# Near part of dilated attention in five score groups a tile instead of six, and the division's store and read-back as two later steps

## The chip, the cores and the metric

One Trainium2 chip, 8 cores. The program runs on all of them at once, each core on half of one batch's query blocks, and no core sends anything to another. The metric is the device time of one execution in microseconds, which the slowest core sets. A core has five engines that run their own instruction queues beside each other: TensorE (PE), VectorE (DVE), ScalarE (ACT), GpSimd (POOL) and SyncE (SP). Semaphores order them. DMA transfers are issued by SyncE and GpSimd.

## The reference, cut to what matters

One decoder layer over x of 4 by 4096 by 1024: RMSNorm, one input projection, two groups of 8 attention heads, an output projection with residual, and a squared-ReLU feed-forward. Head group B is dense causal attention. Head group A, which the change touches, attends along three dilated branches, and the branch outputs are combined by their softmax denominators, which comes to one softmax over all keys of the three branches, with their multiplicity:

```python
DILATED_BRANCHES = ((128, 1), (512, 4), (2048, 16))

def dilated_attention(q, k, v, rel_bias):
    # query t attends, in branch (w,d), to keys t - d*j for j = 0..w/d (causal)
    ...
            logits = jnp.einsum('bqhd,bqkhd->bhqk', qi, kg).astype(jnp.float32) * scale
            logits = logits + bias[None, :, None, :]
            logits = jnp.where(valid[None, None], logits, -jnp.inf)
            m = jnp.max(logits, axis=-1, keepdims=True)
            p = jnp.exp(logits - m)
            den = jnp.sum(p, axis=-1, keepdims=True)
            o = jnp.einsum('bhqk,bqkhd->bhqd', p, vg.astype(jnp.float32)) / den
    ...
        w = jnp.stack(ss) * jnp.exp(m_all - jnp.max(m_all, axis=0, keepdims=True))
        out = jnp.sum(w * jnp.stack(os_), axis=0) / jnp.sum(w, axis=0)
```

The first two branches reach at most 512 positions back: four blocks of 128.

## The kernel before

**Stages.** A core owns 16 of the 32 query blocks of a batch, every second one, and computes keys and values of all 32. Stage 1 is the projections. Stage 2 is attention, in tiles in this order: eight dense heads for the first eight own query blocks (`b`, M = 0), then for each of four pairs p of dilated heads four far tiles (`f`) and four near tiles (`n`, M = 0 to 3), and then eight dense heads for the other eight query blocks (`b`, M = 1). Stage 3 is the output projection and the feed-forward.

**Groups.** A tile is cut into score groups ("units"). Each group is a step S on TensorE (scores into a pair of PSUM banks, 1024 columns wide), a step E on ScalarE (exponential into one of six buffers `pb3`), and a step PV on TensorE (values times exponentials into another pair of banks). The near and far scores take turns between two pairs of banks (`SPA`), a dense head's between three (`SPB`).

**A near tile** is four query blocks (columns i = 0 to 3 of 128) of two heads (512 columns each). The far branch's long offsets are the far tiles' work; the near tile does all keys up to four blocks back. Own key blocks lie 0, 2 and 4 blocks behind the own query blocks, the other core's 1 and 3. `units_near(M)` lists its groups as `(slot, parts)`, a part being (key block, first and last query column). S puts a bias in front with a matmul by the identity, from a table `TT3` with 12 slots of 128 columns, read from `slot + first column` on; then each part's score matmuls add to it (L856 bias, L861 scores). Slots 0 to 5 hold the biases of distances 0, 2, 4, 0, 2, 4, slot 6 holds `UNSEEN` (−16384), and slots 7 to 11 hold distances 1, 3, 1, 3, 1. So the first group is key block 0 against all four query columns with biases 0, 2, 4 and `UNSEEN`, and the sixth is key block 3 against column 3 alone. PV runs one matmul for each part and head (L896).

**The order of the steps.** `order_attention` writes one order for all engines; each engine runs, in that order, those steps that are its own. Iteration k adds S of group k+2, E of group k and PV of group k−3 (lag 3). `O.later(n, fn)` puts a step at the end of an iteration, n groups on. `bring(tile, step)` puts steps ahead of a tile's first S (those whose name begins with l six groups later): `tn` (VectorE builds a pair's near bias tables, L1299), `tp` (GpSimd turns a pair's keys), `lp` (GpSimd loads pieces of the next pair), `lb` (SyncE loads a dense head), and `w` (GpSimd, L1540: waits for the last near PV, then loads half of w_o for the first two heads, and a piece of w_ff1).

**The division.** With a near tile's last PV these steps are added, d counting near tiles from 0 to 15:

- `oc`: VectorE (L1354) adds far and near part into `osb[d % 3]` (L1367), after `fm` of tile d−3: `q.wait_ge(fm_done, 2 * (d - NOSB + 1))`. This frees the PSUM pair of the values for the tile after next. SyncE copies the row of denominators into `den` (L1715).
- `rc`, 5 groups later: VectorE takes the reciprocals (L1375), waiting for that copy; SyncE stores them to DRAM (L1719), waits for the store, and reads them back as 64 equal rows (L1722).
- `fm`, 14 groups later: GpSimd multiplies (L1509, two instructions), waiting for the read-back.

Far tiles have one copy out of PSUM on VectorE each (`of`, L1335). GpSimd's and VectorE's queues run in order, so a step that waits holds everything behind it.

Of the kernel before, what the change touches and what calls it, by code (L numbers as in the profile page):

```python
# [29 lines left out]
UNSEEN = -16384.0  # L30
# [244 lines left out]
def units_near(M):  # L275

    out = []
    for slot, parts in ((3, ((0, 0, 0, 4),)), (2, ((1, 0, 1, 4), (-2, 0, 0, 1))),  # L280
                        (1, ((2, 0, 2, 4), (-1, 0, 0, 2))), (7, ((0, 1, 0, 2), (2, 1, 2, 4))),
                        (8, ((1, 1, 1, 3), (3, 1, 3, 4), (-1, 1, 0, 1))), (0, ((3, 0, 3, 4),))):
        parts = [(block(4 * M + i, other), i0, i1) for i, other, i0, i1 in parts if 4 * M + i >= 0]
        out.append((min(v[1] for v in parts), slot, parts))
    return out
# [16 lines left out]
def order_attention(O, tiles, lag):  # L302


    groups = []
    for kind, load, M, h, units in tiles:
        f = O.nth("f")
        for k, unit in enumerate(units):
            groups.append((kind, load, M, h, f, unit, k == 0, k == len(units) - 1))
    last_use = {}  # L310
    free_for = {}
    out_of = {}
    turns = {"b": 0, "n": 0, "f": 0}
    fi = {}
    for kind, load, M, h, f, unit, first, last in groups:
        if first:
            fi[f] = O.nth("fb" if kind == "b" else "fa")

    def turn_back(end):
        t = O.nth("tq")  # L320
        p = 3 if end else SPB[turns["b"] % len(SPB)]
        turns["b"] += 1
        ready = last_use.get(p)
        last_use[p] = ("t", t + 1)
        O.add("tq", t, p, ready)
        O.later(1 if end else 2, lambda: O.add("tc", t, p))

    def score(k):
        kind, load, M, h, f, unit, first, last = groups[k]
        if first:  # L330
            for what in before.get((kind, load, M), ()):
                if what[0][0] == "l":
                    O.later(6, lambda what=what: O.add(*what))
                else:
                    O.add(*what)
        banks = SPB if kind == "b" else SPA
        p = banks[turns[kind] % len(banks)]
        turns[kind] += 1
        ready = last_use.get(p)
        last_use[p] = ("e", k + 1)  # L340
        out_of[k] = p
        O.add("S", kind, k, load, M, h, unit, first, p, ready)

    def value(k):
        kind, load, M, h, f, unit, first, last = groups[k]
        if first:
            p = 2 if kind == "b" else 3 - f % 2
            free_for[f] = (p, last_use.get(p))
            last_use[p] = ("q", 2 * fi[f] + 2) if kind == "b" else ("o", fi[f] + 1)
        p, ready = free_for[f]  # L350
        if kind != "f" or last:
            O.add("PV", kind, k, load, M, h, f, unit, first, last, p, ready)
        if kind == "b" and (last or unit[0] == lo_last[M]):
            O.add("oq", fi[f], int(last), k, p)
        if last and kind == "b":
            end = k == len(groups) - 1
            if h % 2:
                O.later(1 if end else 3, lambda: turn_back(end))
        elif last and kind == "f":
            O.add("of", fi[f], k, p, M)  # L360
        elif last:
            d = O.nth("d")
            O.add("oc", fi[f], k, p, M, d)
            O.later(5, lambda: O.add("rc", d))
            O.later(14, lambda: O.add("fm", d, M, h))

    score(0)
    score(1)
    for k in range(len(groups) + lag):
        if k + 2 < len(groups):  # L370
            score(k + 2)
        if k < len(groups):
            kind, load, M, h, f, unit, first, last = groups[k]
            O.add("E", kind, k, h, unit, out_of[k])
            if kind == "b" and unit[2]:
                O.add("mb", k, O.nth("mb"), unit)
        if k >= lag:
            value(k - lag)
        O.turn()
# [65 lines left out]
def build_program():  # L445
# [39 lines left out]
    O = Order()  # L485
# [12 lines left out]
    with contextlib.ExitStack() as es:  # L498
# [145 lines left out]
        pb3 = [r3(A.b16(1024), 512) for _ in range(6)]  # L644
# [186 lines left out]
        def pe_a(q, e):  # L831
# [4 lines left out]
            for t in plan_a:  # L836
                k = t[0]
# [48 lines left out]
                elif k == "PV":  # L886
                    _, kind, g, load, M, h, f, unit, first, last, p, ready = t
                    if kind == "f" or first and kind == "n":
                        pair_ready(q, ready)
                    ot = pairs[p]  # L890
                    if kind == "n":
                        q.wait_ge(e_done, g + 1)
                        q.wait_ge(lv_in[load % 2], 32 * (load // 2 + 1))
                        for n, i0, i1 in unit[2]:
                            for hd in range(2):
                                mm = e.matmul(ot[:, hd * 512 + i0 * 128:hd * 512 + i1 * 128],  # L896
                                              lhsT=wide(PA[load % 2]["V"][:, n, hd * 65:(hd + 1) * 65]),
                                              rhs=pb3[g % 6][:, hd, i0 * 128:i1 * 128], start=first, stop=last)
                        mm.then_inc(pv_done, 1)
                    elif kind == "f":  # L900
                        q.wait_ge(e_done, g + 1)
                        for j in range(4):
                            for half, c0 in FAR:
                                for hd in range(2):
                                    mm = e.matmul(ot[:, hd * 512 + j * 128 + c0:hd * 512 + (j + 1) * 128],
                                                  lhsT=wide(PA[load % 2]["VF"][:, half, 4 * M + j, hd * 65:(hd + 1) * 65]),
                                                  rhs=pb3[(g - 1 + half) % 6][:, hd, j * 128 + c0:(j + 1) * 128],
                                                  start=half == 0, stop=half == 1)
                        mm.then_inc(pv_done, 2)
                    else:  # L910
                        q.wait_ge(e_done, g + 1)
                        n, i0, _ = unit
                        if unit[2]:
                            q.wait_ge(mb_done, mask_of[g] + 1)
                        pf = pb3[g % 6].rearrange("p a b -> p (a b)")
                        for i in range(i0, 8):
                            if first and i % 4 == 0:
                                if ready and ready[0] == "q":
                                    q.wait_ge(oq_done, ready[1] - 1 + i // 4)
                                else:  # L920
                                    pair_ready(q, ready)
                            mm = e.matmul(ot[:, i * 128:i * 128 + 65], lhsT=pf[:, i * 128:(i + 1) * 128],  # L922
                                          rhs=head_buf(load)["V"][:, n, :], start=first and i % 4 == 0,
                                          stop=last or (i < 4 and n == lo_last[M]))
                        mm.then_inc(pv_done, 1)
                elif k == "tq":
                    _, t, p, ready = t
                    pair_ready(q, ready)
                    q.wait_ge(oq_done, 4 * t + 4)
                    pst = ps[2 * p].bitcast(BF16)  # L930
                    for i in range(8):
                        mm = e.transpose(pst[:, i * 128:(i + 1) * 128], obq3[t % 2][:, i, :], ident)
                    mm.then_inc(tq_full, 1)
                else:
                    pe_c(q, e, t)
# [359 lines left out]
        def dve_a(q, e):  # L1295
            q.wait_ge(qb_out, 64)
            for t in plan_a:
                k = t[0]
                if k == "tn":  # L1299
# [15 lines left out]
                    for slot, d0, n in ((0, 0, 3), (7, 1, 2)):  # L1315
                        e.tensor_copy(out=T[:, slot * 128:(slot + n) * 128].rearrange("p (d r a) -> p d r a", r=16, a=8),
                                      in_=near[:, d0:d0 + 2 * n - 1:2]).then_inc(tn_tmp, 1)
                    e.memset(T[:, 768:896], UNSEEN)
                    q.wait_ge(tn_tmp, n0 + 2)
                    e.tensor_copy(out=T[:, 384:768], in_=T[:, 0:384])  # L1320
                    e.tensor_copy(out=T[:, 1408:1536], in_=T[:, 896:1024])
                    e.tensor_copy(out=T[:, 1152:1408], in_=T[:, 896:1152]).then_inc(tn_done, 1)
                elif k == "mb":
# [374 lines left out]
        def sp_a(q, e):  # L1698
            for t in plan_a:
# [16 lines left out]
                elif k == "rc":  # L1716
                    d = t[1]
                    q.wait_ge(rc_done, d + 1)
                    e.dma_start(out=rd_d[d].rearrange("(p c) -> p c", c=8), in_=rcp[d % 2]).then_inc(rd_out, 16)  # L1719
                    q.wait_ge(rd_out, 16 * (d + 1))  # L1720
                    q.wait_ge(fm_done, 2 * (d - 1))
                    e.dma_start(out=rbc[d % 2], in_=bass.AP(rd_d.tensor, d * 1024, [[0, 64], [1, 1024]])).then_inc(rb_bc[d % 2], 16)  # L1722
# [212 lines left out]
```

## Time and profile before

| | |
|---|---|
| device time, median of 3 runs | 1436.16 us (1435.45 to 1438.24) |
| device time of the profiled execution | 1436.58 us |
| its span on the slowest core (core 1) | 1434.9 us |
| spans of the cores, 0 to 7 | 1424.1, 1434.9, 1431.0, 1424.7, 1425.8, 1421.0, 1426.5, 1434.4 us |
| mean granted TensorE clock of the cores | 0.975 to 0.984 |
| TensorE matmul busy | 1247.4 us, 87% of the span |
| ScalarE busy | 742.1 us, 52% |
| VectorE, GpSimd busy | 490.3 and 244.6 us |

The span is the time from the first to the last instruction of a core; the device time has 1.68 us more. In the profile's rows an engine's instruction stands with its line, its output and input, their sizes, the count, its busy time and the idle time ahead of it with what ended that. A granted clock of 1.00 is TensorE's full clock.

### The profile page before, as it was taken

Reading aid. Unit: us, or ns where it says so; the run is one execution under the profiler, and the core shown is the slowest. Engines: PE = TensorE matmul, PEld = TensorE weight load, DVE = VectorE, ACT = ScalarE, POOL = GpSimd, SP = SyncE. Lnnn points to the kernel's source line nnn. Section 1 sums busy time; section 2 is a strip of 40 time slices with the busy share of each in tenths; the row PEclk is TensorE's granted clock in tenths of the full one; section 3 lists DMA queues with packets and bytes.
Section 4 is the critical chain, followed back from the end, with each engine's and each line's share of the span. In section 5 each row is a group of like instructions: output and inputs, shape, how many; then the busy total and the mean of one; then the engine's idle time right before and its main releaser. Section 6 shows DMA issues by size and latency. Waiting matters only on the chain.

```text
span 1434.9 us, 26486 instructions; the slowest of 8 cores (1421.0 to 1434.9 us)
## 1 busy us (share of the span) xinstructions
PE 1247.4 (87%) x8920; PEld 640.2 (45%) x8920; DVE 490.3 (34%) x916; ACT 742.1 (52%) x1357; POOL 244.6 (17%) x294
## 2 busy tenths in 40 slices
PE   2878888888986778889888888898999999999998
PEld 1334444444443544444455555454444444444444
DVE  6535445544552342442111111265311411411320
ACT  3545656656566886666799999633301300310310
POOL 4151151152261201533130000032000000000000
PEclk9999999999999899999999999999999999999999
DMA  9973844736359920333679513189612002002001
GB/s 199 176 109 100 148 92 126 146 75 122 64 101 149 284 59 17 125 123 80 128 127 185 109 44 132 44 253 234 118 44 74 1 30 89 0 30 80 9 30 59
DMA packets 106755, 147.54 MB, mean 103 GB/s; under 512 B 35389, under 2 KB 79421, under 8 KB 105856
## 3 DMA queue, kind: packets, MB, share of 16 engines
q1 hardware_dynamic: 77296, 104.90, 30.6%
q0 software_dynamic: 29328, 40.96, 15.9%
q8 instruction: 75, 1.23, 0.4%
q14 instruction: 56, 0.46, 0.1%
HBM read 126.00 MB, written 45.89 MB: 120 GB/s over the span
## 4 chain that ended last, share of the span: by engine, by line
PE 66%; ACT 16%; issue 7%; DVE 5%; DMA 3%; SPq 1%; ACTq 0%; another core or an unknown queue 0%; POOL 0%; DVEq 0%; POOLq 0%
PE pp L971 15%; PE pp L981 15%; ACT arena L1110 10%; PE pp L883 5%; PE pp L951 4%; PE pp L734 4%; PE pp L720 4%; PE pp L742 3%; PE pp L922 2%; PE pp L856 2%; PE pp L896 2%; PE pp L806 2%; PE pp L861 1%; PE pp L701 1%; ACT arena L1024 1%
## 5 line engine op out<-in xcount | busy, mean ns | idle before, releaser
L1110 ACT ACTIVATE arena<-pp,arena 128x1024 bf16<-128x1024 f32 (+7 forms) x384 | 294.7, 929 | 18.9 <-PE pp L883 11.1
L1136 ACT ACTIVATE arena<-pp 128x512 f32<-128x512 f32 x128 | 76.5, 598 | 314.8 <-PE pp L971 313.1
L883 PE MATMUL pp<-arena 128*128 128x512 bf16 (+3 forms) x640 | 181.9, 354 | 49.1 <-ACT arena L1110 37.0
L971 PE MATMUL pp<-arena 128*128 128x512 bf16 x1024 | 222.9, 380 | 0.0
L981 PE MATMUL pp<-arena 128*128 128x512 bf16 x1024 | 221.7, 379 | 0.0
L971 PEld LDWEIGHTS pp<-arena 128*128 128x128 bf16 x1024 | 100.5, 98 | 121.6 <-issue 1.7
L981 PEld LDWEIGHTS pp<-arena 128*128 128x128 bf16 x1024 | 100.2, 98 | 120.8
L922 PEld LDWEIGHTS pp<-arena 128*128 128x128 bf16 x2176 | 115.8, 100 | 73.1 <-issue 23.4
L922 PE MATMUL pp<-arena 128*128 128x65 bf16 x2176 | 134.0, 197 | 14.9 <-DVE arena L1367 5.7
L1408 DVE TENSOR_TENSOR arena<-arena 128x512 bf16<-128x512 f32 x128 | 88.7, 693 | 136.0 <-ACT arena L1136 136.0
L720 PE MATMUL pp<-arena 128*128 128x512 bf16 x384 | 94.9, 396 | 13.9 <-DVE arena L1240 5.6
L1101 ACT ACTIVATE arena<-pp 128x1024 bf16<-128x1024 f32 (+2 forms) x96 | 82.5, 881 | 36.2 <-PE pp L861 25.3
L1328 DVE TENSOR_TENSOR arena<-arena 128x128 bf16<-128x128 bf16 x128 | 30.7, 242 | 199.2 <-ACT arena L1110 199.1
L1415 DVE TENSOR_TENSOR arena<-pp,arena 128x512 f32<-128x512 f32 x32 | 22.1, 692 | 195.9 <-PE pp L981 195.9
L883 PEld LDWEIGHTS pp<-arena 128*128 128x128 bf16 x640 | 46.6, 98 | 84.4 <-issue 77.7
L1442 POOL TENSOR_SCALAR arena<-arena 128x1024 bf16<-128x1024 f32 x32 | 36.1, 1128 | 185.2 <-ACT arena L1013 185.2
L720 PEld LDWEIGHTS pp<-arena 128*128 128x128 bf16 x384 | 37.9, 101 | 60.6 <-issue 24.2
L734 PE MATMUL pp<-arena 128*128 128x512 bf16 x256 | 64.9, 406 | 0.0
L1221 DVE SCALAR_TENSOR_TENSOR arena<-pp,arena 128x512 bf16<-128x512 f32 x48 | 35.9, 747 | 81.8 <-ACT arena L1028 81.8
L1509 POOL TENSOR_TENSOR arena<-arena 64x512 bf16<-64x512 f32 x32 | 40.6, 1270 | 106.1 <-DMA arena<-rd_d 103.8
L951 PE MATMUL pp<-arena 128*128 128x512 bf16 x256 | 57.4, 379 | 0.0
L1570 POOL TENSOR_SCALAR arena<-arena 128x1024 bf16<-128x1024 f32 x16 | 17.9, 1116 | 230.3 <-ACT arena L1128 230.3
(159 smaller groups left out, 1485.0 us busy)
## 6 DMA issues: line engine op xcount, KB each, us to landing
arena<-xr SPq DMA_DIRECT2D x48, 512.0 KB, 7.9
arena<-w_ff POOLq DMA_DIRECT2D x16, 1024.0 KB, 25.8
h_d<-arena SPq DMA_DIRECT2D x16, 512.0 KB, 9.0
arena<-h_d SPq DMA_DIRECT2D x16, 512.0 KB, 3.6
out<-arena SPq DMA_DIRECT2D x16, 512.0 KB, 2.6
vf_d<-arena SPq DMA_DIRECT2D x128, 32.5 KB, 5.8
va_d<-arena SPq DMA_DIRECT2D x8, 520.0 KB, 10.4
vb_d<-arena SPq DMA_DIRECT2D x8, 520.0 KB, 12.5
```

What stands on the lines that cost most here:

```text
L720: mm = e.matmul(ps[b], lhsT=W[:, kk, ft * 128:(ft + 1) * 128], rhs=xnT3[s % 2][:, kk, :], start=(kk == 0), stop=(kk == 7))
L734: mm = e.matmul(ps[b], lhsT=xnT3[s % 2][:, kk, j * 128:(j + 1) * 128], rhs=Wva3[:, kk, :], start=(kk == 0), stop=(kk == 7))
L742: mm = e.matmul(ps[b], lhsT=Wcq3[:, kk, ft * 128:(ft + 1) * 128], rhs=xnT3[0][:, kk, :], start=(kk == 0), stop=(kk == 7))
L883: mm = e.matmul(pairs[p][:, lo * 128:hi * 128], lhsT=P["K"][:, n * 128:(n + 1) * 128], rhs=P["Q"][:, lo * 128:hi * 128], start=True, stop= ...
L922: mm = e.matmul(ot[:, i * 128:i * 128 + 65], lhsT=pf[:, i * 128:(i + 1) * 128], rhs=head_buf(load)["V"][:, n, :], start=first and i % 4 == ...
L951: mm = e.matmul(ps[b], lhsT=mixed, rhs=Wo3[:, f, half * 512:(half + 1) * 512], start=(f == 0), stop=(f == 7))
L971: mm = e.matmul(ps[b], lhsT=W13[:, kk, f * 128:(f + 1) * 128], rhs=hnT4[:, c, kk, :], start=(kk == 0), stop=(kk == 7))
L981: mm = e.matmul(ps[b], lhsT=hid3[:, f, j * 128:(j + 1) * 128], rhs=w2_rows(f)[:, half * 512:(half + 1) * 512], start=(f == 0), stop=(f == 31))
L1101: e.activation(out=pb3[g % 6][:, :, cols], in_=r3(pairs[p], 512)[:, :, cols], func=AF.Exp, scale=SCALE_A).then_inc(e_done, 1)
L1110: e.activation(out=pf[:, i0 * 128:1024], in_=pairs[p][:, i0 * 128:1024], func=AF.Exp, scale=rkB3[:, n, h:h + 1]).then_inc(e_done, 1)
L1136: e.activation(out=rl[n % 2], in_=ps[b], func=AF.Relu).then_inc(free[b], 1)
L1408: e.tensor_tensor(out=hid3[:, f, :], in0=rl[n % 2], in1=rl[n % 2], op=ALU.mult).then_inc(hid_done, 1)
```

## The change

The sixth group's part (key block 3, query column 3) moves into the first group, in place of the fourth column there, whose bias was `UNSEEN`; the first group becomes key block 0 for columns 0 to 2 and key block 3 for column 3. Table slot 6 becomes a copy of the distance 0 slot. The start and stop flags of the value matmuls follow the first and last part of a group, since the tile's first group has two parts now. The division's reciprocal and store (`rc`) move from 5 to 7 groups behind the tile's last PV, and the read-back becomes a step of its own (`rb`) 10 groups behind it, with the two waits that stood ahead of it.

```diff
@@ units_near
-    for slot, parts in ((3, ((0, 0, 0, 4),)), (2, ((1, 0, 1, 4), (-2, 0, 0, 1))),
+    for slot, parts in ((3, ((0, 0, 0, 3), (3, 0, 3, 4))), (2, ((1, 0, 1, 4), (-2, 0, 0, 1))),
                         (1, ((2, 0, 2, 4), (-1, 0, 0, 2))), (7, ((0, 1, 0, 2), (2, 1, 2, 4))),
-                        (8, ((1, 1, 1, 3), (3, 1, 3, 4), (-1, 1, 0, 1))), (0, ((3, 0, 3, 4),))):
+                        (8, ((1, 1, 1, 3), (3, 1, 3, 4), (-1, 1, 0, 1)))):
@@ order_attention
             O.add("oc", fi[f], k, p, M, d)
-            O.later(5, lambda: O.add("rc", d))
+            O.later(7, lambda: O.add("rc", d))
+            O.later(10, lambda: O.add("rb", d))
             O.later(14, lambda: O.add("fm", d, M, h))
@@ pe_a, PV of a near group
-                                              rhs=pb3[g % 6][:, hd, i0 * 128:i1 * 128], start=first, stop=last)
+                                              rhs=pb3[g % 6][:, hd, i0 * 128:i1 * 128],
+                                              start=first and n == unit[2][0][0],
+                                              stop=last and n == unit[2][-1][0])
@@ dve_a, step tn
-                    e.memset(T[:, 768:896], UNSEEN)
                     q.wait_ge(tn_tmp, n0 + 2)
                     e.tensor_copy(out=T[:, 384:768], in_=T[:, 0:384])
+                    e.tensor_copy(out=T[:, 768:896], in_=T[:, 0:128])
@@ sp_a
                     q.wait_ge(rc_done, d + 1)
                     e.dma_start(out=rd_d[d].rearrange("(p c) -> p c", c=8), in_=rcp[d % 2]).then_inc(rd_out, 16)
+                elif k == "rb":
+                    d = t[1]
                     q.wait_ge(rd_out, 16 * (d + 1))
                     q.wait_ge(fm_done, 2 * (d - 1))
                     e.dma_start(out=rbc[d % 2], in_=bass.AP(rd_d.tensor, d * 1024, [[0, 64], [1, 1024]])).then_inc(rb_bc[d % 2], 16)
```

## Rows read from the trace of the kernel before

**Rows 1.** Span and mean granted TensorE clock of two cores.

```profile
core 1: 1434.9 us, clock 0.976
...
core 7: 1434.4 us, clock 0.976
```

**Rows 2.** Windows of core 1: length, busy PE, PEld, DVE, ACT, POOL, clock, DMA, GB/s.

```profile
620.70:660.20 39.50, 35.14 (x357) 17.13 (x358) 15.38 (x34) 26.09 (x33) 18.34 (x19) 1.00 0.38 123
706.00:710.00 4.00, 1.06 (x10) 0.72 (x11) 1.49 (x3) 0.00 (x0) 2.52 (x2) 0.61 1.04 149
```

**Rows 3.** Timeline of core 1, TensorE, one near tile: start, us, instruction [idle before].

```profile
605.83 0.59 PE L856 MATMUL pp<-arena 128*128 128x512 bf16 x2 [0.22 <-ACT arena L1101]
606.35 0.39 PE L861 MATMUL pp<-arena 64*128 64x512 bf16 x2
...
607.12 0.59 PE L856 MATMUL pp<-arena 128*128 128x512 bf16 x2
607.65 0.39 PE L861 MATMUL pp<-arena 64*128 64x384 bf16 x4
...
608.42 0.59 PE L856 MATMUL pp<-arena 128*128 128x512 bf16 x2
...
611.88 0.28 PE L896 MATMUL pp<-arena 128*128 128x128 bf16 x2
612.00 0.28 PE L856 MATMUL pp<-arena 128*128 128x128 bf16 x2
...
612.37 0.60 PE L896 MATMUL pp<-arena 128*128 128x512 bf16 x2
613.27 0.59 PE L856 MATMUL pp<-arena 128*128 128x512 bf16 x2 [0.30 <-ACT arena L1101]
```

**Rows 4.** Timeline of core 1, ScalarE, the same near tile.

```profile
608.20 1.02 ACT L1101 ACTIVATE arena<-pp 128x1024 bf16<-128x1024 f32 x1 [0.28 <-PE pp L861]
...
610.80 1.02 ACT L1101 ACTIVATE arena<-pp 128x1024 bf16<-128x1024 f32 x1 [0.28 <-PE pp L861]
612.11 1.30 ACT L1101 ACTIVATE arena<-pp 128x1024 bf16<-128x1024 f32 x2 [0.28 <-PE pp L861]
```

**Rows 5.** Waits of TensorE, 541 to 720 us, core 1, then core 7.

```profile
PE pp L896 <- DVE arena L1335: 2.5, 2, 1.4
...
PE pp L896 <- DVE arena L1335: 1.1, 2, 0.6
```

**Rows 6.** Timeline of core 1, all engines, end of the last near tile.

```profile
702.54 0.28 PE L896 MATMUL pp<-arena 128*128 128x128 bf16 x2
...
702.73 0.53 SPq L1715 DMA_DIRECT2D arena<-arena  x1
703.38 0.95 POOL L1545 DMA_DIRECT2D arena<-w_o  x1 [2.65 <-PE pp L896]
...
707.51 1.28 DVE L1367 TENSOR_TENSOR arena<-pp,arena 65x512 f32<-65x512 f32 x2
...
708.94 0.49 PE L922 MATMUL pp<-arena 128*128 128x65 bf16 x6 [5.70 <-DVE arena L1367]
```

**Rows 7.** Timeline of core 7, all engines, the same place.

```profile
702.65 0.95 POOL L1545 DMA_DIRECT2D arena<-w_o  x1 [3.42 <-PE pp L896]
...
704.57 2.66 POOL L1509 TENSOR_TENSOR arena<-arena 64x512 bf16<-64x512 f32 x2
...
706.38 0.59 PE L922 MATMUL pp<-arena 128*128 128x65 bf16 x8 [3.87 <-DVE arena L1367]
```

**Rows 8.** Timeline of core 1, VectorE, between the pairs 1 and 2.

```profile
636.34 0.20 DVE L1375 RECIPROCAL arena<-arena 128x8 f32<-128x8 f32 x1 [3.71 <-DMA arena<-arena]
636.51 2.28 DVE L1335 COPY arena<-pp 65x896 f32<-65x896 f32 x2
```

**Rows 9.** Transfers of core 1 from issue to landing: store (L1719), then read-back (L1722).

```profile
DMA to landing us min/median/max: 1.4/1.6/6.9
...
DMA to landing us min/median/max: 3.4/3.5/5.8
```

## Prediction

> **What bounds the kernel now.** I read the spans of the cores first, then the stage that the diff touches by windows, then that stage engine by engine in order of time, and last the queue orders in the code. In the spans two cores set the time, core 1 with 1434.9 and core 7 with 1434.4 us [rows 1]; the profiled execution took 1436.58 us, 1.68 more than the longest span and 0.42 more than the median of the runs, 1436.16. All sums below are made against these spans, and the last step subtracts 0.42.
>
> In the window of head pair 2 TensorE is busy 35.14 of 39.50 us at full clock and ScalarE 26.09 [rows 2], so TensorE sets the pace there. The tile in order of time shows how: its bias, score and value matmuls come without a gap, one group every 1.30 us (607.12 to 608.42), and the tile's whole length is 7.44 us (605.83 to 613.27) [rows 3]. Six groups of 1.30 would be 7.8; the tile is shorter because its sixth group (key block 3, query block 3 alone) is small, and it still holds the tile's one gap: the next tile's first bias matmul waits 0.30 us on ScalarE [rows 3]. ScalarE waits 0.28 for TensorE ahead of each exponential of 1.02 [rows 4]. Two places in the stretch stop TensorE for the division: the first near tile of a pair waits for a far copy (2.5 us in two waits on core 1, 1.1 on core 7) [rows 5], and the first dense head behind the last near tile waits 5.70 us on core 1 and 3.87 on core 7 for the last near tile's add [rows 6, 7].
>
> **The change part by part.** *Six groups to five.* Removed per tile: a bias matmul, a score matmul and a value matmul of 128 columns for each of two heads, one exponential of 128 by 2 columns. Kept work is cut differently: the first group's score and value run as 384+128 instead of 512 columns per head. Rows with both cuts exist: two score matmuls of 512 columns and four of 384 and 128 both take 0.39, and groups with four or six matmuls keep the 1.30 period [rows 3], so the new cut costs nothing, nor do the flags, which add no instruction. What the sixth group costs now: 0.37 us of bias and score (612.00 to 612.37), 0.12 of value (611.88 to 612.00), and the gap that follows, 0.45 by difference. The new tile is five groups of 1.30, 6.50 us, if the gap goes too: 7.44 − 6.50 = 0.94. It should go: the gap's cause is that the next tile's first score goes into the bank that the long fifth exponential empties (612.11 to 613.13; the matmul starts 0.13 later at 613.27). Without the small group that score takes the other bank, emptied at 611.83 (610.80 + 1.02, by the period), and the one after it comes 1.30 later, when the fifth is over. With two banks a bank is asked for again 2.60 us after its score began; bias and score, exponential and the two hand-overs take 608.20 − 607.12 + 1.02 + 0.13 = 2.23 [rows 3, 4], so TensorE stays ahead by 0.37. Sixteen tiles give 15.0 us. Bounds: 7.8 (16 × 0.49, the gap stays) to 15.0, as 1.30 is the group's own time on TensorE. The 16 removed exponentials are hidden already.
>
> At this point a rule of the Trainium skill stands against the row. "TensorE: Matmul & The Clock Gate", section "Back-to-back issue gap", gives a lone warm matmul its columns over 2.4 GHz plus 2.5 ns; six removed of 128 columns are then 0.33 us a tile, and the sum would lose only 5.4 us here instead of 15.0. The trace disagrees with that as a price of the group (0.94), because a wait hangs on it.
>
> *Table.* A memset of one slot becomes a copy of one slot on VectorE, 8 times; an instruction for an instruction on 128 columns. VectorE's own waits (3.71 us in one) hide it, and the reader is a whole pair away: nothing. Without that cover it is at most the shortest row of VectorE, 0.20 each, 1.6 in all [rows 8].
>
> *Reciprocal step `rc` from 5 to 7 groups after a tile's add `oc`.* On VectorE it used to stand between the second and third far copy of the next pair. There the reciprocal waited 3.71 us for the denominators' transfer, and the third and fourth copy ran only behind it (636.34, then 636.51) [rows 8]; the first near tile's value matmuls waited for the third copy. At 7 the third copy (6 groups after `oc`) comes ahead of `rc`, and the fourth is asked for five groups later. So the wait of 2.5 us on core 1, 1.1 on core 7 goes [rows 5]. Bounds 0 to these. What is late next is `rc` itself, and behind it store and read-back, for which nothing waits soon.
>
> *Store and read-back as two steps, 7 and 10.* Within a run of near tiles the new order on SyncE is denominators d+1, store d, read-back d, denominators d+2: with five groups a tile, `oc` of the next tile comes at 5, ahead of 7. Nothing is issued between a store and its read-back, so the split in itself hides nothing there; what it does is that the next denominators no longer queue behind a read-back. That queue is what made the last add late: on core 1 the denominators of tile 14 were issued at 702.73, and the add of tile 15 could start only at 707.51 behind tile 14's reciprocal [rows 6].
>
> *What the shorter tile does to the queue orders.* The multiply `fm` stays 14 groups after `oc`; 14 was 2.3 tiles and is 2.8. `oc` of tile d waits for `fm` of tile d−3 (three buffers `osb`), which was 18 groups behind `oc` of d−3 and is 15 now. Within pairs 0 to 2 that is still enough (rival 3). At the end of pair 3 another step comes between. Count groups from the first of tile 12 as G. Before: `oc` 12 is put in the order at iteration G+8, `fm` 12 at the end of G+21; the first dense head begins with group G+24, which is scored at G+22, and its weight step `w` (w_o and the first w_ff1 piece, on GpSimd's queue, waiting for the last near value) is put there: behind `fm` 12. After: `oc` 12 at G+7, `fm` 12 at the end of G+20; the dense head begins with G+20, scored at G+18: `w` stands ahead of `fm` 12. So GpSimd first waits for tile 15's last value, issues two loads, then multiplies tile 12, and only then may `oc` 15 start, and behind that the first dense value. Also behind `w`: `fm` 13 to 15 and the later weights, for which nothing waits soon; behind `oc` 15 on VectorE: `rc` 14, likewise. Core 7 shows this very sequence with `fm` 13: w_o at 702.65, the multiply 704.57 to 707.23, that is 4.58 us [rows 7]; then the add takes 1.28 and TensorE starts 0.15 later (708.94 against 707.51 + 1.28) [rows 6]. Sum: the restart comes 4.58 + 1.28 + 0.15 + 0.04 = 6.05 us after w_o begins, and w_o begins 0.33 later, since the last value step is a 0.45 one instead of 0.12. Before, the restart came 3.73 after w_o on core 7 and 5.56 on core 1 [rows 6, 7]. So the old wait goes and a new one costs 2.65 us more on core 7, 0.8 on core 1. Bounds: −2.4 on core 7 (nothing but the add in the way, rival 1) to +3.7 (with the largest landings [rows 9] the read-back of tile 12 is there 21.1 us behind that tile's add, by the steps of rival 3, about 1 us after both loads are issued; an estimate).
>
> *Clock.* Behind the 5.70 us wait the granted clock on core 1 was 0.61 in 706 to 710, between the levels 2.4 and 1.2 GHz [rows 2]; core 7 now waits as long, so I add 0.5 there, 0.2 on core 1 (bounds 0 to 1.6, four us at 0.61).
>
> *Sum.* Core 7: 1434.4 − 15.0 − 1.1 + 2.65 + 0.5 = 1421.4. Core 1: 1434.9 − 15.0 − 2.5 + 0.8 + 0.2 = 1418.4. Core 7 is slowest: 1421.4 + 1.7 − 0.4 = 1422.7.
>
> **The rivals.** *1: the last wait goes.* If the multiply of tile 12 is not held behind `w`, the last add starts with the last value and the restart comes about 1.3 us after w_o. For it: that is what moving `rc` and the read-back frees. Against it: the order counted above. Core 7: 1434.4 − 15.0 − 1.1 − 2.4 − 0.5 = 1415.4, time 1416.7.
>
> *2: only the matmuls go, the gap stays.* Without a short group ScalarE never catches up, and TensorE waits once a tile. For it: the one gap of a tile is a wait for ScalarE [rows 3]. Against it: 0.37 us of slack. Saved 7.8: 1434.4 − 7.8 − 1.1 + 2.65 + 0.5 = 1428.7, time 1430.0. With the price of the Trainium skill's section named above it would be 1432.4.
>
> *3: slower, through `fm` 4p ahead of `oc` 4p+3.* Place: VectorE in pairs 0 to 2. Let `oc` 4p start at 0. The next add ends at 7.8, the store is issued behind the next denominators (0.53) at 8.4, lands in 1.6, the read-back in 3.5 [rows 9], two multiplies take 2.66: 16.2. `oc` 4p+3 is due at 19.5, and the second far tile's value needs it four groups later, some 1.02 each by an exponential, so the multiply may end as late as 22.2: 6.0 us to spare. The largest landings, 6.9 and 5.8 [rows 9], add 7.6 and would cost 1.6 a pair. To undo the 13 us, store and read-back would have to take 15.5 together; beyond that the time passes 1436. For it: store and read-back of two tiles a pair now fall into the burst of GpSimd's loads for the next pair (the denominators that met it kept VectorE waiting 3.71 us [rows 8]). "DMA: Bandwidth & Descriptors", section "Issuing engines are not separate DMA queues", of the Trainium skill says these share the same 16 engines. Against it: no such landing in 16.
>
> **How the numbers follow.** The forecast 0.62, its own range 1418 to 1427 from the clock, the far-copy wait and 2 us in the last wait; rival 1 0.12; rival 2 0.14; rival 3 0.05; mixtures of 2 and 3 that end near the old time 0.07. About 0.2% (2.9 us) is what a measurement of this kernel can tell from no change: faster is below 1433.3. Faster 0.90, same 0.05, slower 0.05. The range that leaves out at most 2 in 10 goes from below rival 1, 1415, to above rival 2, 1431.
>
> **What would show it.** Right: near tiles 6.50 us long without a wait on ScalarE at their start; no wait of near values on a far copy; on GpSimd w_o and w_ff ahead of the multiply of tile 12, and TensorE's wait on the last add 6 us or more on every core. Wrong: tiles of 6.8 or more; a short last wait (rival 1); near or far values waiting on the add in pairs 0 to 2 (rival 3).

## The result and the profile after

The changed kernel takes 0.9899 of the time before (95% interval 0.988 to 0.9919): 1421.25 to 1425.9 us, against 1435.45 to 1439.97 us, median 1438.75, of the kernel before on the same chip. Here and below, executions in which the cores of a whole die ran slower at a lower clock are left out. The forecast was 1422.7. The profiled execution took 1425.9 us. In the changed kernel the lines named in the prediction stand one to five further down: bias L857, scores L862, near values L897, far bias L870, dense scores L884, dense values L925, the add `oc` L1370, reciprocal L1378, far copy L1338, `fm` L1512, w_o L1548, store L1722, read-back L1727.

Spans and clocks, answering to [rows 1]. In this execution neither of the two cores that set the time before sets it; core 4 does.

```profile
core 1: 1416.1 us, clock 0.980
...
core 4: 1424.3 us, clock 0.971
...
core 7: 1413.5 us, clock 0.979
```

One near tile of core 7 on TensorE, bias matmuls only, from its first group to that of the next tile; answers to [rows 3].

```profile
629.22 0.59 PE L857 MATMUL pp<-arena 128*128 128x512 bf16 x2
...
630.52 0.59 PE L857 MATMUL pp<-arena 128*128 128x512 bf16 x2
...
631.82 0.59 PE L857 MATMUL pp<-arena 128*128 128x512 bf16 x2
...
633.12 0.59 PE L857 MATMUL pp<-arena 128*128 128x512 bf16 x2
...
634.42 0.59 PE L857 MATMUL pp<-arena 128*128 128x512 bf16 x2
...
635.72 0.59 PE L857 MATMUL pp<-arena 128*128 128x512 bf16 x2
```

Five groups of 1.30, 6.50 us in all, and no wait in any row. Before, it was 7.44 with a gap of 0.30. ScalarE still waits 0.17 to 0.28 for TensorE ahead of each exponential here, as in [rows 4], so TensorE still leads.

All waits of TensorE on core 7 from 541 to 720 us (line, line waited for, sum, times, longest); answers to [rows 5].

```profile
PE pp L925 <- DVE arena L1370: 6.3, 1, 6.3
PE pp L884 <- ACT arena L1113: 3.6, 17, 0.4
PE pp L857 <- ACT arena L1104: 2.7, 4, 0.7
PE pp L857 <- ACT arena L1108: 2.4, 3, 0.8
PE pp L870 <- ACT arena L1108: 1.6, 4, 0.7
PE pp L935 <- DVE arena L1338: 1.4, 1, 1.4
```

The wait of near values on a far copy is gone, here and on the other seven cores. The first row is the new wait: it was 3.87 on this core and 5.70 on core 1, and it is 6.3 on every core now. The waits of L857 and L870 on ScalarE lie among the far tiles and in the first near tile behind them (up to 0.79 us each), where the kernel before has them too; the later near tiles have none.

VectorE of core 7 between pairs, answering to [rows 8]: three of the four far copies now stand ahead of the reciprocal, which finds its denominators there.

```profile
618.95 3.46 DVE L1338 COPY arena<-pp 65x896 f32<-65x896 f32 x3
622.33 0.19 DVE L1378 RECIPROCAL arena<-arena 128x8 f32<-128x8 f32 x1
623.49 1.09 DVE L1338 COPY arena<-pp 65x896 f32<-65x896 f32 x1 [0.97 <-PE pp L908]
```

The end of the last near tile on core 7, all engines, answering to [rows 6, 7].

```profile
680.65 0.60 PE L897 MATMUL pp<-arena 128*128 128x256 bf16 x6
...
681.82 0.95 POOL L1548 DMA_DIRECT2D arena<-w_o  x1 [16.78 <-PE pp L897]
682.77 0.91 POOL L1549 DMA_DIRECT2D arena<-w_ff  x1
683.74 5.46 POOL L1512 TENSOR_TENSOR arena<-arena 64x512 bf16<-64x512 f32 x4
...
686.56 1.28 DVE L1370 TENSOR_TENSOR arena<-pp,arena 65x512 f32<-65x512 f32 x2 [8.12 <-POOL arena L1512]
...
687.99 0.60 PE L925 MATMUL pp<-arena 128*128 128x65 bf16 x8 [6.31 <-DVE arena L1370]
688.40 1.04 PE L884 MATMUL pp<-arena 128*128 128x512 bf16 x2
```

It reads as the prediction counted it: GpSimd sits idle for 16.78 us until the last near value is done, issues w_o and w_ff, and only then multiplies tile 12 (and, without a pause, tile 13: four instructions in one row); the add of tile 15 starts when tile 12's two multiplies are over, and TensorE starts behind the add, 6.17 us after w_o. The last row shows the clock too: a dense score pair of 0.59 us takes 1.04. Windows of core 7 (length, busy PE, PEld, DVE, ACT, POOL, clock, DMA, GB/s), answering to the second row of [rows 2]:

```profile
684.00:688.00 4.00, 0.01 (x1) 0.04 (x2) 1.39 (x3) 0.00 (x0) 3.57 (x4) 0.66 1.11 175
688.00:692.00 4.00, 4.00 (x33) 2.32 (x34) 0.00 (x0) 2.23 (x2) 1.20 (x1) 0.50 1.24 203
692.00:696.00 4.00, 3.78 (x55) 2.40 (x53) 0.20 (x1) 3.82 (x5) 0.00 (x0) 0.99 1.07 144
```

### The profile page after: what moved, and what is told of

It reads as the page before. It is cut to its first block, busy times and chain, and to the rows that moved or that the text cites. A ratio compares the mean times of both kernels' runs of the same rounds, so it can differ in the third digit from the quotient of the medians.

```text
span 1424.3 us, 26200 instructions; the slowest of 8 cores (1413.5 to 1424.3 us)
## 1 busy us (share of the span) xinstructions
PE 1227.8 (86%) x8730; PEld 638.2 (45%) x8888; DVE 492.5 (35%) x916; ACT 737.2 (52%) x1341; POOL 244.8 (17%) x294
## 4 chain that ended last, share of the span: by engine, by line
PE 67%; ACT 14%; issue 7%; DVE 4%; SPq 3%; DMA 2%; POOL 1%; ACTq 0%; DVEq 0%; another core or an unknown queue 0%; POOLq 0%
PE pp L974 16%; PE pp L984 15%; ACT arena L1113 9%; PE pp L884 5%; PE pp L954 4%; PE pp L735 4%; PE pp L721 4%; PE pp L897 3%; PE pp L743 3%; PE pp L857 2%; PE pp L807 2%; PE pp L862 2%; PE pp L925 2%; PE pp L702 1%; PE pp L710 1%
## 5 line engine op out<-in xcount | busy, mean ns | idle before, releaser
L884 PE MATMUL pp<-arena 128*128 128x512 bf16 (+3 forms) x587 | 170.9, 355 | 53.8 <-ACT arena L1113 37.9
L925 PE MATMUL pp<-arena 128*128 128x65 bf16 x2176 | 132.7, 196 | 19.1 <-DVE arena L1370 6.3
L925 PEld LDWEIGHTS pp<-arena 128*128 128x128 bf16 x2176 | 114.6, 99 | 73.1 <-issue 23.4
L1104 ACT ACTIVATE arena<-pp 128x1024 bf16<-128x1024 f32 (+2 forms) x80 | 78.1, 981 | 25.4 <-PE pp L862 14.4
L884 PEld LDWEIGHTS pp<-arena 128*128 128x128 bf16 x640 | 46.6, 98 | 88.0 <-issue 82.1
L721 PEld LDWEIGHTS pp<-arena 128*128 128x128 bf16 x384 | 37.9, 101 | 58.9 <-issue 22.5
L1512 POOL TENSOR_TENSOR arena<-arena 64x512 bf16<-64x512 f32 x32 | 40.6, 1270 | 75.3 <-DMA arena<-rd_d 72.9
```

What stands on the lines that cost most here:

```text
L721: mm = e.matmul(ps[b], lhsT=W[:, kk, ft * 128:(ft + 1) * 128], rhs=xnT3[s % 2][:, kk, :], start=(kk == 0), stop=(kk == 7))
L884: mm = e.matmul(pairs[p][:, lo * 128:hi * 128], lhsT=P["K"][:, n * 128:(n + 1) * 128], rhs=P["Q"][:, lo * 128:hi * 128], start=True, stop= ...
L1104: e.activation(out=pb3[g % 6][:, :, cols], in_=r3(pairs[p], 512)[:, :, cols], func=AF.Exp, scale=SCALE_A).then_inc(e_done, 1)
```

## Experiments

The table cuts the stretch of dilated attention in three, from the start times of TensorE's rows: the period of a pair (first far bias of a pair to that of the next), the shortest from the second pair on, and the longest where some are longer; the last pair (first far bias to the start of the last near value step); and the tail (from there to the first transpose behind the first two dense heads of M = 1). The last two are means over the eight cores. The ratio is to the kernel before as it ran in the same session.

| kernel | pair | last pair | tail | ratio (95%) |
|---|---|---|---|---|
| before | 38.44, some to 39.5 | 42.36 | 58.75 | 1 |
| changed | 34.41, one 34.6 | 38.42 | 62.08 | 0.9899 (0.988 to 0.9919) |
| five groups only | 34.41, some to 35.5 | 43.33 | 62.22 | 0.9942 (0.9919 to 0.9964) |
| division only | 38.44 | 42.36 | 55.59 | 0.996 (0.9936 to 0.9983) |
| changed, no split | 34.41, one 34.7 | 38.43 | 62.04 | 0.9899 (0.9879 to 0.9919) |
| changed, weights later | 34.41, one 34.7 | 38.42 | 58.97 | 0.9863 (0.9838 to 0.9888) |
| changed, own buffer | 34.41, some to 35.0 | 38.42 | 55.90 | 0.9853 (0.9834 to 0.9871) |
| five groups, own buffer | 34.41, some to 35.4 | 42.83 | 56.86 | 0.9916 (0.9888 to 0.9944) |

**Five groups only.** The changed kernel with the division as before.

```diff
-            O.later(7, lambda: O.add("rc", d))
-            O.later(10, lambda: O.add("rb", d))
+            O.later(5, lambda: O.add("rc", d))
```

> The five groups alone, the division as before (reciprocal, store and read-back in one step 5 groups behind the add). Theory A: near tiles of 6.50 us, pairs 1 to 3 about 4.0 us shorter each; the far-copy waits in front of near values (0.3 to 1.4 us each, two on a core) stay; on GpSimd w_o still stands ahead of the multiply of tile 12, so the wait on the last add is 6 us or more on all cores. Time 0.990 to 0.992 of the kernel before, 0 to 2.5 us over the changed kernel. If instead the later division steps were what shortens the stretch, the time would be above 0.995.

It missed: 0.9942 is slower than the 0.990 to 0.992 expected. The groups give what they should (34.41), and the far-copy waits are back on five of the eight cores (on core 1 1.4 us in two waits), but the last pair is 4.9 us longer than in the changed kernel. Core 1 there, SyncE, VectorE and TensorE (lines: store L1721, read-back L1724, denominators L1717, reciprocal L1377, add L1369, dense scores L883, dense values L924):

```profile
681.00 0.34 SPq L1721 DMA_DIRECT2D rd_d<-arena  x1
687.40 0.45 SPq L1724 DMA_DIRECT2D arena<-rd_d  x1
687.94 0.54 SPq L1717 DMA_DIRECT2D arena<-arena  x1
...
691.45 0.20 DVE L1377 RECIPROCAL arena<-arena 128x8 f32<-128x8 f32 x1 [8.90 <-DMA arena<-arena]
691.69 1.28 DVE L1369 TENSOR_TENSOR arena<-pp,arena 65x512 f32<-65x512 f32 x2
...
693.12 0.59 PE L883 MATMUL pp<-arena 128*128 128x512 bf16 x2 [3.79 <-DVE arena L1369]
...
704.30 0.60 PE L924 MATMUL pp<-arena 128*128 128x65 bf16 x8 [6.30 <-DVE arena L1369]
```

The store of tile 12 is issued behind a dense head's loads and needs 6.4 us before the read-back can follow; the denominators of tile 13 queue behind both on SyncE; the reciprocal that wants them stands ahead of the add of tile 14 on VectorE; and that add must free a PSUM pair which a dense head's scores use too. So the division's old order makes two adds late in the five-group kernel: tile 14's (3.79 us) and tile 15's (6.30). The later steps remove the first; the second they leave.

**Division only.** Six groups, with the later steps.

```diff
-            O.later(5, lambda: O.add("rc", d))
+            O.later(7, lambda: O.add("rc", d))
+            O.later(10, lambda: O.add("rb", d))
```

> The division's steps alone (7 and 10 groups), six groups a tile. Theory A: near tiles stay at 7.44 us; the far-copy waits go; the multiply of tile 12 stands ahead of w_o here, and the denominators of tile 14 no longer queue behind a read-back, so the wait on the last add falls to about 2 us on every core (from 2.6 to 5.7). Slowest cores gain 3 to 7 us: 0.996 to 0.998 of the kernel before. If the later steps only move the waits: last wait 4 us or more and 1.000.

As expected: pairs of 38.44 on all cores, no wait of near values on a far copy, and a last wait of 1.2 us on all eight, less than the 2 expected, where before had 2.6 to 5.7. This fits what the prediction said made the old last add late, the denominators that queue behind a read-back. With six groups a tile, `fm` 12 stands ahead of the weights on GpSimd, so the new wait can't arise.

**No split.** The read-back right behind the store, both at 7.

```diff
-            O.later(10, lambda: O.add("rb", d))
+            O.later(7, lambda: O.add("rb", d))
```

> The changed kernel with the read-back put right behind the store, both 7 groups behind the add, so that the split is undone and the later step kept. The prediction's claim (nothing is issued between a store and its read-back, so the split in itself hides nothing): same instructions in the same order on SyncE in the run of near tiles, ratio to before 0.990, within 0.15% of the changed kernel; last wait 6.3 us as there. Rival (the three groups between the two free SyncE for something): slower than the changed kernel by 0.2% or more.

0.9899, as the changed kernel, with a last wait of 6.3 on every core. The split does nothing; the move from 5 to 7 is the whole of the division's part.

**Small group third.** The kernel before, with its small group third of six instead of last (the stop flag of the value matmuls then stands on the last part of the last group; that line is left out here).

```diff
                         (2, ((1, 0, 1, 4), (-2, 0, 0, 1))),
-                        (1, ...), (7, ...), (8, ...), (0, ((3, 0, 3, 4),))):
+                        (0, ((3, 0, 3, 4),)), (1, ...), (7, ...), (8, ...)):
```

> The kernel before with its small group (key block 3 for column 3) as the third group of the tile instead of the sixth; the same work in another order. Theory A (the gap comes from the two banks: behind a small group the next score asks for a bank that a long exponential has not emptied yet): the wait on ScalarE of 0.2 to 0.3 us moves with the small group, to the fourth group's bias matmul, and the tile stays at 7.4 us. Rival 2 (ScalarE is short of time over a tile): the wait stays at the start of a tile.

One run, 1441.85 us, within the 1438.29 to 1447.63 (median 1439.69) of the kernel before beside it. Core 1, TensorE, the small group's bias, the bias of the group behind it, and the same one tile later:

```profile
603.90 0.28 PE L856 MATMUL pp<-arena 128*128 128x128 bf16 x2
...
605.17 0.59 PE L856 MATMUL pp<-arena 128*128 128x512 bf16 x2 [0.29 <-ACT arena L1102]
...
612.61 0.59 PE L856 MATMUL pp<-arena 128*128 128x512 bf16 x2 [0.29 <-ACT arena L1102]
```

The gap has moved with the small group, and the tile is 7.44 as before (605.17 to 612.61). So the gap belongs to the small group and not to the change of tile, and that is why it went with the group.

**Weights later.** The changed kernel with the weight step `w` put six groups later, where the loads go.

```diff
-                if what[0][0] == "l":
+                if what[0][0] in "lw":
```

> The changed kernel with one edit: GpSimd's weight steps w come 6 groups later, so that the multiply of near tile 12 stands ahead of the first of them on GpSimd's queue again. Theory A (the last add waits for the multiply of tile 12, and that is held behind w_o and w_ff1): TensorE's wait on the last add falls from 6.3 us on every core to about 2.3 (the read-back of tile 12, issued at 685.6 on core 4, lands near 689.2, multiplies to 691.9, add to 693.2); the restart comes some 4 us earlier and the clock does not fall or falls for less long; time 4 to 5 us under the changed kernel, 0.986 of the kernel before. Theory B (the last add is late because the store and read-back of tile 12 come late under the loads of dense head 9): wait of 5 us or more stays, time as the changed kernel, 0.990.

The wait fell from 6.3 to 3.0, 3.4, 3.2, 3.4, 3.7, 2.6, 3.9 and 3.3 us on cores 0 to 7, more than the 2.3 expected, and the tail fell by 3.1 on the mean. So the weights on GpSimd's queue cause a good part of the wait, and a part of it is left. Core 2 shows what is late next:

```profile
683.88 0.54 SPq L1722 DMA_DIRECT2D rd_d<-arena  x1
687.85 0.45 SPq L1727 DMA_DIRECT2D arena<-rd_d  x1
...
691.99 2.67 POOL L1512 TENSOR_TENSOR arena<-arena 64x512 bf16<-64x512 f32 x2 [15.15 <-DMA arena<-rd_d]
694.61 0.95 POOL L1548 DMA_DIRECT2D arena<-w_o  x1
...
694.83 1.28 DVE L1370 TENSOR_TENSOR arena<-pp,arena 65x512 f32<-65x512 f32 x2 [5.01 <-POOL arena L1512]
...
696.26 0.40 PE L925 MATMUL pp<-arena 128*128 128x65 bf16 x8 [3.20 <-DVE arena L1370]
```

The multiply now goes ahead of w_o, but waits for the read-back. The store of tile 12 held that back by 3.97 us, where 1.6 is the median of [rows 9]: it was issued 3.3 us after a dense head's last load, with the DMA engines 0.95 busy from 682 to 686 us.

**Own buffer.** The changed kernel with the last near tile's add writing into the place of the turned keys, free by then, instead of `osb[0]`, which holds tile 12; a later load into that place then waits for all multiplies.

```diff
+        def osb_of(d):
+            return osb15 if d == 15 else osb[d % NOSB]
@@ dve_a, step oc
-                    q.wait_ge(fm_done, 2 * (d - NOSB + 1))
-                    if d >= NOSB:
+                    if d < 15:
+                        q.wait_ge(fm_done, 2 * (d - NOSB + 1))
+                    if NOSB <= d < 15:
...
```

> The changed kernel, except that the last near tile's add writes into a buffer of its own (the place of the turned keys, free by then) and so no longer waits for the multiply of tile 12. Theory A (the 6.3 us wait on the last add is nothing but this buffer, held by GpSimd's order: w_o, the w_ff piece, then the multiply): the wait on the last add falls from 6.3 to about 1.2 us, the add's own length, on every core, although w_o still stands ahead of the multiply; the clock behind it stays at its upper level; the time goes from about 1424 to about 1418, ratio to before about 0.986, and it beats the version with the weight step six groups later, in which 2.6 to 3.9 us were left. Rival (the add is late for another reason, such as GpSimd's DMA issues slowing VectorE, or the next thing in the queues takes the buffer's place): the wait stays at 3 us or more, ratio 0.988 to 0.990.

0.9853, with a last wait of 1.2 us on all eight cores and a tail 6.2 us shorter. Core 4 (here w_o L1554, `fm` L1518, add L1376, dense values L930):

```profile
686.99 1.28 DVE L1376 TENSOR_TENSOR arena<-pp,arena 65x512 f32<-65x512 f32 x2 [2.98 <-PE pp L902]
...
687.38 0.95 POOL L1554 DMA_DIRECT2D arena<-w_o  x1 [16.72 <-PE pp L902]
...
688.42 0.40 PE L930 MATMUL pp<-arena 128*128 128x65 bf16 x8 [1.18 <-DVE arena L1376]
688.67 0.59 PE L889 MATMUL pp<-arena 128*128 128x512 bf16 x2
...
689.29 5.47 POOL L1518 TENSOR_TENSOR arena<-arena 64x512 bf16<-64x512 f32 x4
```

GpSimd's order is the changed kernel's, weights first and then the multiply, but nothing on TensorE's path hangs on it now: the add starts as the last value ends. This beats both kernels. The wait is 5.1 us shorter and the tail 6.2; the rest, about 1.0 us, goes with the clock: behind the 1.18 us wait the score pair keeps its 0.59.

**Five groups, own buffer.** The first experiment with that buffer too: the two diffs together.

> Five groups with the division as before (the second experiment), and the own buffer for the last near tile's add as well. Theory A (the later division steps are worth something by themselves, because read-back 12 ahead of denominators 13 on SyncE makes the add of tile 14 late, on which a dense head's scores wait): the wait of the last add goes to about 1.2 us, but the wait of 3 to 4 us on a dense score and the waits of near values on a far copy (0.2 to 1.4 us a pair) stay; ratio about 0.990, some 0.4% above the changed kernel with the same buffer. Rival (all that the second experiment lost at this place hung on the one late buffer): ratio within 0.15% of the changed kernel with the buffer.

0.9916, where about 0.990 was expected, and 0.6% above the 0.9853 with the later steps, where 0.4% was: the last pair is 4.4 us longer, the tail 1.0. A dense score waits 1.8 to 4.3 us for the add of tile 14 on every core, as in the first experiment without the buffer. The wait on the last add is 1.0 to 1.2 on five cores; on three it is 2.4 to 2.7, where 1.2 was expected. There the last add stands on VectorE behind the reciprocal of tile 14, which waits for its denominators. Core 0 (reciprocal L1383, add L1375, dense values L929):

```profile
692.68 0.20 DVE L1383 RECIPROCAL arena<-arena 128x8 f32<-128x8 f32 x1 [4.46 <-DMA arena<-arena]
692.85 1.28 DVE L1375 TENSOR_TENSOR arena<-pp,arena 65x512 f32<-65x512 f32 x2
...
694.28 0.40 PE L929 MATMUL pp<-arena 128*128 128x65 bf16 x8 [2.71 <-DVE arena L1375]
```

So the two costs are separate in the main: the later reciprocal frees tile 14's add, the buffer tile 15's; and tile 15's add is free on every core only with both.

## Why the prediction was right, and where its terms were off

*Six groups to five: right, and 1 us too small.* The new near tile is 6.50 us, 0.94 less, as worked out. The wait behind the small group is gone, and the small-group-third run shows that it was the small group's own. The size was off because the sum took all 16 tiles alike. A pair without other waits is 4.03 us shorter (38.44 to 34.41); three tiles of 0.94 are 2.82 of that, and the rest, 1.21, is the M = 0 tile (7.52 to 6.31), which had not been read. Three pairs of 4.03 and 3.94 in the last make 16.0 against the 15.0 of the sum. Rival 2, that the gap stays, is out.

The rule weighed there, from the Trainium skill, "TensorE: Matmul & The Clock Gate", section "Back-to-back issue gap", made the six matmuls worth 0.33 us a tile; the trace does not agree with it as the price of the group, which was 0.94. The other figure of that section of the Trainium skill, some 81 ns per matmul of 128 columns in a stream with weight loads, gives 0.49 for six, an estimate, and this agrees with the group's own time in the rows, 0.37 + 0.12. The rest of the 0.94 is the wait that came with the group.

*The far-copy wait: right.* It is gone on all cores, by the order on VectorE that the prediction counted: third copy, then reciprocal.

*What the division's steps are worth: mis-sized.* The prediction gave them the far-copy wait (1.1 to 2.5 us) and no more, and said only that the next denominators no longer queue behind a read-back. With five groups that queue would have cost a second late add: the groups alone are 0.9942 and the whole change 0.9899, and the last pair and tail differ by 4.9 + 0.1 us. The step was priced against the order of before, in which six groups gave each add more time, and not against the five-group order in which it would run. The total wasn't hurt, as the sum never charged the groups with a stall that the later steps take away. That the two parts alone (0.58% and 0.40%) add up to about the 1.01% of both does not make them independent: alone, the later steps shorten the tail by 3.2 us; on top of the five groups, the last pair by 4.9. That the split hides nothing was right, and shown.

*The wait on the last add: right.* The prediction's order on GpSimd is there, and the restart comes 6.17 us after w_o on core 7, against 6.05 worked out; the wait is 6.3 on every core, where "6 us or more" was said. Its cause is shown from two sides: moving the weights takes away about half of it, another buffer all of it but the add itself. Rival 1, the last wait goes, is what the own-buffer run does, and needed a change of its own. On core 7 the tail grew by 2.76 (59.45 to 62.21), against 2.65 in the sum; on core 1 by 0.86 (61.26 to 62.12), against 0.8.

*Clock: wrong, the cost was there before.* The sum added 0.5 us on core 7 and 0.2 on core 1 for a clock that falls behind the longer wait. But it had fallen on core 7 behind the old wait of 3.87 us too, where a dense score pair already took 1.04 instead of 0.59. Core 7 of the kernel before:

```profile
706.79 1.04 PE L883 MATMUL pp<-arena 128*128 128x512 bf16 x2
```

From the first dense value behind the wait to the end of the tail core 7 took 54.87 us before and 54.87 after, core 1 54.86 and 54.77. So the change added nothing there; the tails grew by the wait and the larger last value step alone. What the clock costs in all behind such a wait is about 1.0 us (this stretch has 54.73 us on the mean of the changed kernel, 53.69 with the own buffer).

*Rival 3* did not cost TensorE a wait in the changed kernel, but it came nearer than the 6.0 us to spare. On core 1 the add of tile 7 waits for the multiply on GpSimd and comes 6.52 us behind that of tile 6, against 5.51 on core 0, where nothing holds it. In three other runs with the later steps (weights later, own buffer, no split) four cores show a far value that waits 0.2 to 0.5 us for a far copy behind such a late add.

*Which core sets the time: wrong, and the near hit is luck in part.* The sums were made for cores 7 and 1. From the first far bias to the end of the tail these lost 15.2 (221.65 to 206.43) and 15.4 us (221.99 to 206.56), against 13.0 and 16.5 in the sums. The first pair makes much of the difference between the two: core 7 lost 5.53 there and core 1 2.64, where 4.03 is the gain of a pair without other waits. The mean over all cores lost 13.3 (219.2 to 206.0), within the interval of the times, 11.7 to 17.3 us (1438.75 times 0.0081 to 0.012). But the slowest core now is core 4, whose stretch began at 547.17, when the others began at 536.4 to 543.0. These starts are set by the stages ahead; in the trace of the kernel before they lie from 529.6 to 541.8, with the cores in another order. So that the time itself came within 3.2 us of the forecast owes something to luck: the forecast was reckoned from 1436.16 us, where the kernel before has a median of 1438.75, and the starts alone lie 10.7 us apart.

What stays open: the first pair is 35.7 to 37.9 us long in the profiled execution, 1.3 to 3.5 more than the later ones (before 39.7 to 42.5 against 38.44). On core 7 the excess lies in its far tiles and its M = 0 tile. No experiment was aimed at it.

## What to carry to other kernels

Price a removed instruction by the stretch that it shortens, with the waits that hang on it, and read one tile of each kind before multiplying. When a loop body gets shorter, every delay counted in its steps becomes another order on the queues: count, for the last tiles above all, what now stands ahead of each late step on each engine, and which buffer waits behind it. A step that is harmless in the old order may be dear in the new one, so price each part of a change in the order that the other part makes.

## What the runs showed of the hardware beyond what was expected

The same small store of a tile's reciprocals takes 1.6 us by the median of [rows 9] (6.9 at most); issued behind a dense head's loads on SyncE it held the read-back back by 3.97 us (weights later, core 2) and 6.4 us (five groups only, core 1). Behind loads that another engine issued a store is late too. In the changed kernel, on core 7, SyncE's store of tile 14 comes 20 us after its last load of a dense head, but 5.7 us after GpSimd's load of w_ff, and the read-back can follow only 6.75 us later:

```profile
688.50 0.53 SPq L1722 DMA_DIRECT2D rd_d<-arena  x1
...
695.25 0.45 SPq L1727 DMA_DIRECT2D arena<-rd_d  x1
```

The Trainium skill says in "DMA: Bandwidth & Descriptors", section "Issuing engines are not separate DMA queues", that transfers started by ScalarE, SyncE or GpSimd run on the same 16 DMA engines and interleave; this trace agrees with it.

TensorE's clock fell behind shorter waits than the 5.70 us of [rows 6] too: behind 3.87 us on core 7 of the kernel before, as shown above, and behind 2.81 us. Core 1 of the five-group kernel with its own buffer, dense scores behind a wait of 2.81 us, near values, and then the first dense values behind a wait of 1.18:

```profile
685.66 0.75 PE L888 MATMUL pp<-arena 128*128 128x512 bf16 x2 [2.81 <-DVE arena L1375]
686.20 1.06 PE L901 MATMUL pp<-arena 128*128 128x256 bf16 x4
...
691.71 0.40 PE L929 MATMUL pp<-arena 128*128 128x65 bf16 x8 [1.18 <-DVE arena L1375]
691.95 0.59 PE L888 MATMUL pp<-arena 128*128 128x512 bf16 x2
```

Behind 2.81 us four value matmuls take 1.06 instead of 0.60, and the granted clock from 684 to 690 us is 0.72, between the two levels of 2.4 and 1.2 GHz; behind 1.18 us the scores take their usual 0.59.
